# Differential attention: a second buffer for the second map, and the combination moved behind both masks

**Trace summary.** One profiled execution on the slowest core, in us unless ns is written; L12 is line 12 of the kernel. 1 busy time (PEld: TensorE's weight loads), 2 busy tenths in 40 slices (PEclk: granted clock), 3 DMA queues, 4 the chain that ended last, 5 costly groups with the idle time before them and its releaser, 6 DMA issues. The chain is left out here.

```text
span 866.4 us, 13169 instructions; the slowest of 8 cores (858.0 to 866.4 us)
## 1 busy us (share of the span) xinstructions
PE 810.6 (94%) x4906; PEld 765.5 (88%) x4906; DVE 484.4 (56%) x896; ACT 414.0 (48%) x794; POOL 304.4 (35%) x170
## 2 busy tenths in 40 slices
PE   5999999989999999997799999887999998999996
PEld 3788789989999999996698988877989997999986
DVE  3556522118878889973677776024535663936721
ACT  4534331035354456543566666255656558673420
POOL 4100041124354356553744344130013333556751
PEclk9999999999999999999999999999999999999998
DMA  6353334133443454659995480299936222324543
GB/s 196 115 171 123 109 98 143 40 92 106 141 150 110 145 157 143 181 188 250 267 231 119 91 192 33 63 278 247 247 96 193 73 71 74 110 84 125 163 132 119
DMA packets 64945, 122.72 MB, mean 142 GB/s; under 512 B 7281, under 2 KB 40305, under 8 KB 63474
## 3 DMA queue, kind: packets, MB, share of 16 engines
q1 hardware_dynamic: 61570, 109.82, 45.3%
q10 hardware_dynamic: 3312, 12.06, 4.7%
HBM read 96.49 MB, written 25.36 MB: 141 GB/s over the span
## 5 line engine op out<-in xcount | busy, mean ns | idle before, releaser
L1015 POOL TENSOR_TENSOR keep_turns<-keep_x,keep_turns 128x1024 fp32r<-128x1024 f32 (+1 forms) x43 | 89.8, 2090 | 170.1 <-ACT keep_turns L1008 170.1
L664 DVE RECIPROCAL qk_qk<-qk_qk 128x384 f32<-128x384 f32 (+3 forms) x47 | 113.4, 2413 | 19.6 <-ACT qk_qk L621 19.6
L502 POOL TENSOR_TENSOR early_lo<-keep_x,early_hi 128x1024 fp32r<-128x1024 f32 x25 | 60.0, 2399 | 76.5 <-ACT early_hi L498 76.5
L587 POOL TENSOR_TENSOR qk_qk_lo<-qk_qk,qk_qk_hi 128x384 fp32r<-128x384 f32 (+3 forms) x47 | 46.1, 980 | 80.8 <-ACT qk_qk_hi L629 80.8
L692 PE MATMUL qk_acc<-keep_turns,early_hi 128*128 128x416 f32 (+2 forms) x208 | 68.1, 327 | 3.7 <-PEq L135 3.7
L693 PE MATMUL qk_acc<-early_kv_lo,early_hi 128*128 128x416 f32 (+2 forms) x208 | 68.1, 327 | 0.0
L694 PE MATMUL qk_acc<-keep_turns,early_lo 128*128 128x416 f32 (+2 forms) x208 | 68.0, 327 | 0.0
L692 PE MATMUL qk_acc<-keep_q_hi,early_hi 128*128 128x384 f32 x200 | 67.1, 336 | 0.3 <-POOL early_lo L502 0.2
L693 PE MATMUL qk_acc<-keep_q_lo,early_hi 128*128 128x384 f32 x200 | 66.9, 334 | 0.0
L694 PE MATMUL qk_acc<-keep_q_hi,early_lo 128*128 128x384 f32 x200 | 66.9, 334 | 0.0
L805 POOL TENSOR_TENSOR aa_prob<-aa_prob,aa_stat 128x2048 f32<-128x2048 f32 x12 | 43.2, 3601 | 65.2 <-DVE aa_stat L856 65.2
(11 more groups left out here) (203 smaller groups left out, 2231.8 us busy)
## 6 DMA issues: line engine op xcount, KB each, us to landing
keep_x<-in_w_qk SPq DMA_DIRECT2D x25, 512.0 KB, 4.9
keep_turns<-q SPq DMA_DIRECT2D x92, 96.0 KB, 6.6
keep_turns<-k_a SPq DMA_DIRECT2D x16, 512.0 KB, 7.3
keep_x<-in_w_mrg ACTq DMA_DIRECT2D x15, 512.0 KB, 5.3
keep_x<-in_x SPq DMA_DIRECT2D x12, 512.0 KB, 3.8
keep_x<-in_w_mrg SPq DMA_DIRECT2D x12, 512.0 KB, 3.6
keep_near<-in_bias_b SPq DMA_DIRECT2D x15, 320.0 KB, 9.1
v_a<-val_v_out SPq DMA_DIRECT2D x16, 256.0 KB, 2.6
```

Of the source, the lines that this page charges most:

```text
L502: pool_e.tensor_tensor(w_lo[n % n_w], w_raw[n % 2], w_hi[n % n_w].bitcast(F32), ALU.subtract).then_inc(w_low, 1)
L587: pool_e.tensor_tensor(qk_lo[m % 2][:, 0:w], qk[m % 2][:, 0:w], qk_hi[m % 2][:, 0:w].bitcast(F32), ALU.subtract).then_inc(lo_ready, 1)
L664: dve.reciprocal(r[:, 0:w], r[:, 0:w]).then_inc(inv_ready, 1)
L1015: pool_e.tensor_tensor(w_lo[j % n][:, 0:ks, :], raw[j % n][:, 0:ks, :], w_hi[j % n][:, 0:ks, :].bitcast(F32), ALU.subtract).then_inc(w_low, 1)
```

**Timings so far.**

- time, median of 3 runs: 875.91 us (873.99 to 878.13)
- profiled execution: its own time, its span: 868.25 us, 866.4 us
- busy share of the span: TensorE, VectorE, ScalarE, GpSimd: 94%, 56%, 48%, 35%
- stretch 404 to 556 us (branch A), busy us of 152: TensorE, VectorE, ScalarE, GpSimd: 141.97, 97.96, 88.43, 61.96
- TensorE in 440 to 460 and 480 to 500 us: 20.00 of 20 us in both

**Reference program.**

```
def diff_attention(q, k, v, lam, lam_init, subln_g):   # per block of 128 queries
    s = einsum('bqhcd,bkhcd->bhcqk', qi, k) * scale    # two maps c = 0, 1 of each head
    p = softmax(s - slopes * abs(qpos - kpos), axis=-1)
    a = p[:, :, 0] - lam * p[:, :, 1]
    o = einsum('bhqk,bkhe->bqhe', a, v)
    o = rms_norm(o, subln_g) * (1 - lam_init)
```

**Change tried.** Map 1 gets two buffers instead of one. VectorE's list for unit u becomes: two masks of map 0, first mask of map 1, the reciprocal for GpSimd, second mask of map 1, the combination of unit u-1. The wait that keeps a mask of map 1 from overwriting a map still in use is moved back by one unit to fit. Nothing else changes; the lists of the other engines are the same.

```diff
-        prob = [[pool.sb(f"prob{c}{s}", [P, keys]) for s in range((3, 1)[c])] for c in range(2)]
+        prob = [[pool.sb(f"prob{c}{s}", [P, keys]) for s in range((3, 2)[c])] for c in range(2)]
...
-                if c == 1 and u >= 1:
-                    dve.wait_ge(mapped, u)
+                if c == 1 and u >= 2:
+                    dve.wait_ge(mapped, u - 1)
...
-                dve.scalar_tensor_tensor(prob[0][u % 3][:], prob[1][0][:], st[:, 10:11], prob[0][u % 3][:],
+                dve.scalar_tensor_tensor(prob[0][u % 3][:], prob[1][u % 2][:], st[:, 10:11], prob[0][u % 3][:],
                                          ALU.mult, ALU.add).then_inc(mapped, 1)
...
                     for j in range(n_chunk):
                         scores_of(u, 0, j)
                     maximum(u, 0)
-                if u:
-                    combine(u - 1)
                 if u < units:
                     scores_of(u, 1, 0)
...
                     for j in range(1, n_chunk):
                         scores_of(u, 1, j)
                     maximum(u, 1)
+                if u:
+                    combine(u - 1)
```

**Estimate beforehand.** TensorE was taken to bound the kernel mid-branch A. Ten units losing about 2.2 us (20 to 21 us), 1 us gained at the first and 1 to 2 us for splits led to 897 us, between 886 and 907.

**After the run.** The kernel now needs 1.8% more time.

The changed kernel takes 890.26 us (median of 4 runs, 888.63 to 894.07), the kernel before 874.95 us in the same comparison (873.95 to 878.13). The ratio is 1.0175, with a 95% interval of 1.0129 to 1.0221: slower by some 15 us.

What follows compares the result with a forecast made beforehand.

Steps and rivals of the forecast that it cites:

- No gain mid-stage: Middle of branch A: combination ready 4.8 us before its transposes, TensorE without a gap, so putting it later gains nothing.
- GpSimd's operation holds the combination back: Behind the last mask: VectorE's two-input SBUF operations wait for GpSimd's 3.60 us scaling; at the start 4.42 us, usually 2.35.
- 2.2 us per unit, ten units, 20 to 21 us in all: Branch A: transposes begin at about 496.85 instead of 494.66; ten units pay about 2.2 us, the last of them less.
- About 1 us gained by the first unit: Start of branch A: combination no longer holds up a mask (TensorE wait 4.5 us), but its transposes soon wait; 1 us left.
- 1 to 2 us for GpSimd's weight splits (L1015): Branch A: splits directly after the scaling can hold up a combination 2.4 us more, in about three units; 1 to 2 us.
- the way to no loss: Branch A: no hold, TensorE waits 0.5 us per unit, 4.5 us at start pays; 875 us; chance within 0.5%: 0.06.

**Why the prediction was right, and which terms were off.**

The main cause: the combination (L838 and L841, which subtracts the scaled second map) was moved to where GpSimd is scaling the next unit's first map (L805, 3.60 us). VectorE's two operations of the combination read both inputs from SBUF, the cores' on-chip memory, and the first of them that is issued during the scaling does not end before the scaling has; this is called the hold below. TensorE then waits for the combination in every unit. Mid-stage a unit, taken from its first transposes to the next unit's, grew from 10.43 to 12.21 us where TensorE had no wait before, and from 11.66 to 12.21 us where it had one. Branch A grew by 15.7 us, from 154.1 to 169.8; the kernel lost 15.3 us, from 874.95 to 890.26.

With the scaling released only after the combination, all else as in the changed kernel, a unit took 10.96 us, branch A 156.3 us and the kernel 1.0035 times the kernel before; with the scaling cut to 128 of 2,048 columns, 10.97 us, 156.7 us and 1.0045. So of the 1.78 us in a unit, 1.25 are the hold and 0.53 the later place behind both masks. With the second buffer alone, branch A stayed at 154.2 us.

On the hold itself, the Trainium skill, page "SBUF — State Buffer", section "Who interferes with whom", says that a VectorE instruction with two SBUF inputs contends with a GpSimd instruction that reads SBUF. By its section "Summary: rules for kernel authors", of two such instructions the second to issue is blocked until the first finishes. The trace agrees: the factor (L838), on 128x1 elements, took 1.40 us and ended at 469.57, with GpSimd's operation at 469.56, where 0.16 us is its time alone; VectorE's mask of the scores (L823), which has one input in PSUM, kept its 1.22 us beside the same operation.

The steps of the prediction, one by one:

- No gain mid-stage, because the combination was ready 4.8 us before its use and TensorE had no gap: right that nothing was gained, since the move only used up that lead. That TensorE had no gap held in six of the nine steps from the second unit to the eleventh. In the other three it already waited for ScalarE; in 460 to 480 us of the kernel before it was busy 19.28 of 20 us.
- GpSimd's operation holds the combination back, read from the first combination of the stage (4.42 us instead of 2.35): right: with the scaling moved behind the combination, or cut to 128 columns, the factor took 0.16 us mid-stage instead of 1.40.
- 2.2 us per unit, ten units, 20 to 21 us in all: mis-sized. From the first unit's transposes to the eleventh's, these ten steps took 16.3 us more than before (124.4 instead of 108.1, medians of the cores). Six paid 1.78 us, since the factor had been issued 1.39 us before the scaling's end and ended with it, where the prediction had put it and its gaps, some 0.3 us, behind the scaling; another 0.1 us had been lost in rounding the end of the exponential. Three paid 0.55 us, because there the wait for ScalarE already took up most of the delay. The first paid 3.9 us: behind its 4.1 us wait for the combination TensorE's granted clock on the slowest core was 0.50 from 433 to 438 us, which the prediction did not count. This last error goes against the other two, so that the sum is as near as it is partly by luck.
- About 1 us gained by the first unit: about right. Its first transposes begin 25.8 us after the first scores instead of 27.2 us (medians of the cores). TensorE's wait of 4.5 us for a mask went, and a wait of 4.1 us for the combination came, by the same hold.
- 1 to 2 us for GpSimd's weight splits (L1015) that follow the scaling and hold the combination up further: wrong. In mid-stage they came after the combination had begun and waited for it instead; the split at 482.52 took 3.91 us, and nothing waited for that. At the start two splits did matter, ahead of a scaling and not behind it: the second unit's reciprocal was done at 425.44, but its scaling began at 427.25, when the splits had ended. By an estimate from these rows that made the hold on the first combination up to 1.8 us longer; no run moved the splits.
- Against the way to no loss, by which GpSimd would not hold VectorE and TensorE would wait 0.5 us per unit: freed of the hold the wait was 0.33 us, and the kernel came out 0.35% to 0.45% slower rather than level. The 4.5 us at the start did not pay for it in full: with the scaling released after the combination, ScalarE waited 7.87 us for a weight's transfer on the slowest core, and a transpose 3.6 us for ScalarE.

**What to carry to other kernels.**

Before an operation is moved within an engine's list, look at what the other engines do at its new time: here VectorE work with two SBUF inputs, placed beside a GpSimd operation of 3.60 us, was late by what was left of that operation, even where it had one column. The sign is an operation whose duration varies and whose end falls together with the end of GpSimd's. If such an operation must be late, release GpSimd's work behind it: here that took the unit from 12.21 to 10.96 us by moving one reciprocal.

And look for idle time on the busiest engine in every unit and not in a sample: of nine units three already had a wait, and a delay that cost 1.78 us elsewhere cost 0.55 us there.

**What the runs showed of the hardware that was not expected.**

The hold works in both directions. In the kernel after, a weight split was issued while a combination was running; VectorE's and GpSimd's timelines:

```profile
481.81 2.35 DVE L841 SCALAR_TENSOR_TENSOR aa_prob<-aa_prob,aa_stat 128x2048 f32<-128x2048 f32 x1
```

```profile
482.52 3.91 POOL L1015 TENSOR_TENSOR keep_turns<-keep_x,keep_turns 128x1024 fp32r<-128x1024 f32 x1 [0.76 <-ACT keep_turns L1008]
```

The split took 3.91 us where others of its size take 2.4, and ended 2.27 us after the combination's end at 484.16: this time GpSimd came second and waited.

The short waits, up to 1.57 us in each unit, left TensorE's granted clock at 1.00 from 460 to 560 us, its level of 2.4 GHz. After the one wait of 4.11 us at the start it was 0.50 from 433 to 438 us, its level of 1.2 GHz, and the first four transposes took 1.11 us instead of 0.60. It had already been 0.81 in 424 to 428 us, where TensorE was busy without a gap; no run here shows why.

```profile
433.06 1.11 PE L937 MATMUL aa_turn<-keep_ident,aa_prob 128*128 128x128 f32 x4 [4.11 <-DVE aa_prob L841]
```
